# First norm's multiply on VectorE, w_v and w_z one block later, and other steps for the scaling of w_out

## The diff under test

The multiply of the first norm's tiles goes from GpSimd to VectorE: block 0 before the adaLN results are taken up, block 1 after them, blocks 2 and 3 after the `hT` writes of blocks 0 and 1. GpSimd keeps the two small operations of the root. The loads of w_v and w_z are issued after GpSimd's third block in place of its second. The scaling of w_out tiles happens at steps 12, 20, 28, 36 of heads 0 to 3 in place of steps 3, 13, 23, 33.

```diff
-            if b == 0 and h < 4 and k % 10 == 3:
-                yield ("ws", h * 4 + k // 10)
+            if b == 0 and h < 4 and k in (12, 20, 28, 36):
+                yield ("ws", h * 4 + k // 8 - 1)
...
         e.copy(sc_b[:], cT[:]).then_inc(*dve_prep.tick("sc_b"))
+        dve_norm(e, 0, 0)
...
+    def dve_norm(e, b, q4):
+        for i in range(4):
+            t = q4 * 4 + i
+            e.wait_ge(*rooted.at(b, 0, q4, i, 1))
+            if q4 > 1:
+                e.wait_ge(*PS.of("nt", b, 0, q4 - 2, 7).full)
+            e.ts(xn_a[t % 8][:], xts[t % 8][:], nstat[:, 2, t:t + 1], None, ALU.mult).then_inc(*xnormed.tick(b, 0, q4, i))
...
-    def pool_norm(e, b, w, q4, src, xn):
+    def pool_norm(e, b, w, q4):
...
-            e.wait_ge(*rooted.at(b, w, q4, i, 1))
-            if q4 > 1:
-                e.wait_ge(*PS.of("nt", b, w, q4 - 2, 7).full)
-            e.ts(xn[t % 8][:], src(t), nstat[:, 2, t:t + 1], None, ALU.mult).then_inc(*xnormed.tick(b, w, q4, i))
...
             if b == 0:
+                dve_norm(e, b, 1)
                 for q4 in range(4):
                     dve_turned(e, b, 0, q4, scl1, 0)
+                    if q4 < 2:
+                        dve_norm(e, b, q4 + 2)
...
-                    pool_norm(e, b, 0, q4, lambda tt: xts[tt % 8][:], xn_a)
-                    if q4 == 1:
+                    pool_norm(e, b, 0, q4)
+                    if q4 == 2:
                         pool_first_vz(e, b)
```

## The computation

```python
mod = silu(c) @ w_ada + b_ada                    # shift1, scale1, gate1, shift2, scale2, gate2
h = rms_norm(x, norm1_g) * (1 + scale1) + shift1  # the first norm
proj = h @ w_in                                   # q, k, v, z, xbc, dt
y_attn = rms_norm(moba_attention(q, k, v), attn_norm_g)   # causal own block + top-3 past blocks
y_ssm = rms_norm((ssd(xbc, dt) + xs * d_skip) * silu(z), ssm_norm_g)
x = x + gate1 * (concat([y_attn, y_ssm]) @ w_out)
x = x + gate2 * conv_ffn(rms_norm(x, norm2_g) * (1 + scale2) + shift2)
```

## Baseline

| | |
|---|---|
| time, median of 3 runs | 2623.1 us |
| range of the runs | 2621.21 to 2653.93 us |
| profiled execution: time | 2617.77 us |
| profiled execution: span of the slowest core | 2616.2 us (cores 2591.9 to 2616.2) |
| TensorE matmul busy | 2400.7 us, 92% |
| VectorE / ScalarE / GpSimd busy | 60% / 57% / 39% |
| share of the last chain | PE 70%, DMA 8%, DVE 6%, issue 6%, ACT 6%, POOL 3% |
| of that chain | DMA wof<-w_out 2%, DMA xt<-x 2%, DMA mk<-scr_mask 1% |
| VectorE idle before the mask multiplies | 66.1 us, of which 40.8 us for DMA mk<-scr_mask |

### One profiled run, no edit

One profiled execution on the slowest core, in us unless ns is written; L12 is line 12 of the kernel. 1 busy time (PEld: TensorE's weight loads), 2 busy tenths in 40 slices (PEclk: granted clock), 3 DMA queues, 4 the chain that ended last, 5 costly groups with the idle time before them and its releaser, 6 DMA issues.

```text
span 2616.2 us, 50411 instructions; the slowest of 8 cores (2591.9 to 2616.2 us)
## 1 busy us (share of the span) xinstructions
PE 2400.7 (92%) x14440; PEld 1237.9 (47%) x14440; DVE 1579.8 (60%) x3128; ACT 1490.9 (57%) x2966; POOL 1009.0 (39%) x1366
## 2 busy tenths in 40 slices
PE   2779888888989999999998999999997999999998
PEld 2534344444555544444454444445554554444444
DVE  1669774555663375648475899657775337474654
ACT  3557665766883263427263777579887336252432
POOL 4445555222114533335354355611112553343333
PEclk9889999999989999999999999999998999999999
DMA  9665657676223164526333222142223216343441
GB/s 221 129 146 119 130 104 155 164 155 147 78 77 131 49 201 129 169 89 216 91 106 124 72 60 77 36 138 66 67 74 115 73 61 223 96 153 97 122 129 49
DMA packets 115848, 303.37 MB, mean 116 GB/s; under 512 B 13584, under 2 KB 32336, under 8 KB 113728
## 3 DMA queue, kind: packets, MB, share of 16 engines
q1 hardware_dynamic: 98864, 253.95, 30.4%
q0 software_dynamic: 16720, 46.21, 11.7%
HBM read 308.23 MB, written 54.87 MB: 139 GB/s over the span
## 4 chain that ended last, share of the span: by engine, by line
PE 70%; DMA 8%; DVE 6%; issue 6%; ACT 6%; POOL 3%; SPq 1%; DVEq 0%; ACTq 0%; POOLq 0%
PE ps L114 62%; PE ps L117 4%; PE ps L121 4%; DMA wof<-w_out 2%; DVE accv L139 2%; DMA xt<-x 2%; DMA wx<-scr_wx 2%; ACT agv L124 1%; DVE agv L139 1%; POOL actT L127 1%; ACT junk L124 1%; DMA mk<-scr_mask 1%; ACT PT L124 1%; ACT L124 1%; SPq L162 1%
## 5 line engine op out<-in xcount | busy, mean ns | idle before, releaser
L114 PE MATMUL ps<-hT,wup 128*128 128x512 bf16 x2816 | 616.3, 379 | 0.0
L139 DVE SCALAR_TENSOR_TENSOR agv<-ps,pfm_sb,agv 128x511 f32<-128x511 f32 x704 | 481.7, 742 | 53.6 <-ACT agv L124 38.8
L114 PEld LDWEIGHTS ps<-hT,wup 128*128 128x128 bf16 x2816 | 275.5, 98 | 327.8
L124 ACT ACTIVATE agv<-ps,pfm_sb 128x512 f32<-128x512 f32 x352 | 266.0, 777 | 259.5 <-POOL actT L127 165.5
L127 POOL TENSOR_TENSOR actT<-agv 128x512 bf16<-128x512 f32 x176 | 224.1, 1273 | 370.2 <-ACT agv L124 338.5
L124 ACT ACTIVATE PT<-ps 128x512 bf16<-128x512 f32 (+3 forms) x640 | 316.1, 538 | 73.8 <-PE ps L114 69.1
L114 PE MATMUL ps<-wdn,actT 128*128 128x512 bf16 x1408 | 309.3, 379 | 1.4 <-POOL actT L127 1.4
L127 DVE TENSOR_TENSOR tb<-ps,gate_bc 128x512 f32<-128x512 f32 x128 | 88.5, 691 | 341.4 <-PE ps L114 341.4
L127 POOL TENSOR_TENSOR x<-x,tb 128x512 f32<-128x512 f32 x128 | 162.6, 1270 | 333.4 <-DVE tb L127 310.3
L117 PE MATMUL ps<-vtok,PT 128*128 128x129 bf16 x2176 | 231.1, 224 | 38.6 <-DVE PT L127 33.1
L114 PE MATMUL ps<-hT,wqk 128*128 128x512 bf16 x1024 | 257.0, 384 | 7.4 <-DVE kT L139 5.0
(11 more groups left out here) (181 smaller groups left out, 3610.4 us busy)
## 6 DMA issues: line engine op xcount, KB each, us to landing
wup<-scr_wup SPq DMA_DIRECT2D x176, 512.0 KB, 3.8
mk<-scr_mask SPq DMA_DIRECT2D x96, 256.0 KB, 3.7
x<-x SPq DMA_DIRECT2D x48, 512.0 KB, 4.1
wx<-scr_wx SPq DMA_DIRECT2D x82, 256.0 KB, 2.8
y<-x SPq DMA_DIRECT2D x32, 512.0 KB, 5.1
scr_wup<-w_up POOLq DMA_DIRECT2D x22, 512.0 KB, 8.8
wdn<-scr_wdown SPq DMA_DIRECT2D x22, 512.0 KB, 5.2
scr_v<-vst SPq DMA_DIRECT2D x64, 132.0 KB, 1.9
```

What stands on the lines that cost most here:

```text
L114: return NO_INST if self.h is None else self.h.matmul(out, lhsT=lhsT, rhs=rhs, start=start, stop=stop)
L124: return NO_INST if self.h is None else self.h.activation(out=out, in_=in_, func=func, **kw)
L139: return NO_INST if self.h is None else self.h.scalar_tensor_tensor(out=out, in0=in0, scalar=scalar, in1=in1, op0=op0, op1=op1)
```

## On the chip

Run time went down by 0.9%.

| | before | after |
|---|---|---|
| time, median of 6 runs | 2645.25 us | 2607.19 us |
| range | 2621.21 to 2875.51 | 2593.94 to 2694.42 |
| ratio to before | | 0.991, 95% interval 0.9882 to 0.9937 |
| profiled span, slowest core | 2616.2 us | 2597.5 us |
| profiled span, median of the cores | 2602.7 us | 2585.2 us |

The kernel became 0.9% faster, clear of the scatter. The ratio is taken from runs in which no die was slowed; the medians above hold all runs, and 0.991 of 2623 us is 2599.5 us.

The account below looks back on a forecast made before the run. The rest of the kernel was taken as bound by TensorE, passing the gains on: 2623 less 7 for the norm less 14 for the masks gives 2602 us, 8 in 10 within 2586 to 2619.

Parts of the forecast that it names:

- The norm: 6 to 8 us, last transposes near 69 us: First norm: without GpSimd's multiply the last transposes start near 69 us, not 76.7, gaining 6 to 8 us.
- Loading w_v and w_z 4 us later costs nothing.: First norm: the later weight loads cost nothing, since the first matmul on them comes long after.
- The masks: half of 27.6 us, 12 to 16 us: Attention, first heads: scaling at step 12 no longer holds the masks; half of TensorE's 27.6 us wait goes, 12 to 16.
- The way to the other side: Attention: GpSimd's w_out waits stall TensorE up to 7 us in six places, about 2640 us; no chance of its own.
- Less a few us in SSD.: SSD, after the norm: weight loads collide anew and perhaps take back a few us of the gain.

## Afterwards

### Why the prediction came out so

The main cause of the measured 0.991 is the order of work in SyncE's queue during attention. Before, the scaling of a w_out tile stood at step 3 of a head, right ahead of the masks at step 4, and the queue waited for that tile. TensorE then waited 29.4 us for masked probabilities in the first heads of the first sequence, and 9.4 us after the change. With the new steps alone the kernel took 0.9949 of before (0.991 to 0.9987), and its attention stretch 329.6 us in place of 348.7, the same as with the whole change. With only the scaling of step 3 moved to step 5, behind the masks, it took 0.9922 (0.9901 to 0.9943), and 3.7 us of the wait were left: the place in the queue is the cause. The traffic of the w_out loads is not: with 15 of 16 loads left out and the scaling still ahead of the masks, so that both the traffic and the waits for these loads were gone, it took 0.992 (0.9893 to 0.9947), no more of a gain. The norm's part gave the rest: alone it took 0.9972 (0.9956 to 0.9988).

**The time.** The forecast was 2602 us from 2623, a ratio of 0.992, in a range of 2586 to 2619. The measured median is 2607.19 us and the ratio 0.991, some 24 us where 21 was forecast. Two steps behind that number failed: the half of the mask wait that was taken to stay, and the w_v and w_z loads that were taken to cost nothing either way. That the total came so close is in part luck.

**The norm: 6 to 8 us, last transposes near 69 us.** They started at 68.7 us (median of the cores) in place of 75.5, VectorE's multiply took 0.75 us where 0.6 to 1.1 was taken, and the first dt matmul, which needs the whole norm, came 5.9 us earlier. With the norm's part alone the kernel gained about 7 us. So the size of the term stood, near its lower end, but for a reason that it did not name, as the next step shows.

**"Loading w_v and w_z 4 us later costs nothing."** The reason given for it held: TensorE's wait for w_v in SSD was 11.4 us before and 11.3 us after. Yet it was set down as neutral, while the whole estimate of the norm needed it. With the multiply moved and these loads left in their old place, the dt matmul started at 80.4 us: the multiply alone is worth 1.5 us, not 6 to 8. With the loads moved and the multiply left on GpSimd it started at 82.9 us against 81.9 before. Only both together give 76.0. The sum had taken GpSimd away as the pacemaker and not asked what would pace the norm next: the last tiles of x. With the loads in their old place ScalarE waited for them, and on the slowest core they took 12.7 us from issue to landing (median), against 9.5 with w_v and w_z (3 MB as they land) behind them. That the later loads were part of the change was, for this term, luck. The Trainium skill, "DMA: Bandwidth & Descriptors", section "Issuing engines are not separate DMA queues", says that transfers started by different engines run on the same 16 DMA engines and interleave. By that rule loads issued by GpSimd can hold up rows issued by SyncE, and the 12.7 against 9.5 us agrees. It is not the whole account, since before the change the same loads stood at the same place and the last tile of x landed in 6.3 to 9.1 us, against 12.7 to 15.5 with the multiply moved; what makes that difference stays open.

**The masks: half of 27.6 us, 12 to 16 us.** The mechanism was right, and this is the term of the sum that was mis-sized. TensorE's wait fell by 20 of 29.4 us and the attention stretch by 18.8. The other half was taken to be the mask reads' own slowness beside other loads, which would stay. With the scaling only moved behind the first four mask reads, and every load kept, 3.7 us of the wait stayed, so about an eighth of it can be of that kind, and the rest was the wait for a w_out tile ahead of the masks in the queue. With 15 of the 16 w_out loads left out and the scaling ahead of the masks 10.2 us stayed, but 6.2 of them in head 0, whose load was kept. Why 9.4 us stay after the change, where the scaling at step 5 left 3.7, no run shows.

**The way to the other side: GpSimd's waits for w_out loads at steps 20 and 36 stall TensorE.** It did not come. Those waits are 31.3 us after the change (median of the cores, 38.3 before), and TensorE's waits for tiles that GpSimd clears went from 0.6 to 1.5 us (11.1 on one core). The kernel with the scaling at step 5 shows how little they weigh: GpSimd waited 87 us for the loads, TensorE 4.5 us for GpSimd, and the kernel was not slower for it.

**"Less a few us in SSD."** SSD read 347.6 us after the change against 344.0 before, but no loss shows. Three kernels whose code up to the end of SSD is that of before (the new steps alone, the scaling at step 5, the w_out loads left out) took 352.8, 347.6 and 346.9 us there, and between cores of one execution it spans some 20 us. The difference between 0.9949 for the steps alone and 0.9922 with step 5 stays open; their intervals overlap, and their attention stretches, 329.6 and 327.9 us, differ by 1.7.

### What to carry to other kernels

In a queue that runs in program order, look at what stands just ahead of the transfer that an engine waits for: a wait for unrelated work there holds the transfer back by all that is left of the wait, and moving that work two steps on can mend it. And when the pacemaker of a stage is taken away, ask which input the other engines will now reach before it has landed; a change that gains nothing by itself (later weight loads) can be what lets the other one gain.

### What the runs showed of the hardware

- A VectorE multiply by a per-row scalar, 128x1024 float32 from SBUF to SBUF, takes 0.75 us, less than one of 128x512 float32 from PSUM to bfloat16 (0.81 us), and two thirds of GpSimd's 1.12 us. The Trainium skill, "VectorE: DVE Perf Modes", section "Mode 2×_2P — use both read ports for one tensor", says that such a float32 operation on one tensor runs at twice the pace when source and result are in SBUF, and that PSUM sources can't; the two durations agree.
- The two engines slow each other when this multiply overlaps GpSimd's work: GpSimd's root of 128x1 took 0.55 us alone and 0.84 to 1.10 us beside it, and one multiply that began beside a GpSimd memset took 1.88 us in place of 0.75, on the path to the last transposes. The Trainium skill, "SBUF — State Buffer", section "Who interferes with whom", says that GpSimd and the two-port modes of VectorE share a pair of ports that one of them holds for a whole instruction, so that the other stands. The 1.88 us, against 0.75 and a memset group of 1.48, is in line with it, though spans on GpSimd are rough.
- The same collision ends in two ways. On all eight cores that multiply began 0.15 us after the first of three memsets. On cores 0 and 1 it took 1.88 us and the memsets 1.48; on cores 2 to 7 it took 0.92 or 0.93 us and the memsets 2.03, the second of them 1.08 us in place of 0.53. What decides between the two is not shown.
